# Local attention in steps of two key-value heads, their products alternating on halves of the TensorE array

### What is the reference?

```python
def relative_bias(rel, table):
    return jnp.moveaxis(table[rel_bucket(rel)].astype(jnp.float32), -1, 0)[None]

def sink_attention(q, k, v, bias, valid, sinks):
    n_blk, _, n_q, n_k = bias.shape
    bias = bias.reshape(n_blk, SWA_KV_HEADS, SWA_REP, n_q, n_k)
    s = jnp.einsum('bnqgrd,bnkgd->bngrqk', q, k).astype(jnp.float32) * (SWA_HEAD_DIM ** -0.5) + bias[None]
    s = jnp.where(valid[None, :, None, None], s, NEG_INF)
    sink = sinks.astype(jnp.float32).reshape(1, 1, SWA_KV_HEADS, SWA_REP, 1, 1)
    m = jnp.maximum(jnp.max(s, axis=-1, keepdims=True), sink)
    p = jnp.exp(s - m)
    p = p / (jnp.sum(p, axis=-1, keepdims=True) + jnp.exp(sink - m))
    return jnp.einsum('bngrqk,bnkgd->bnqgrd', p.astype(v.dtype), v)
...
def trunk(x, past_len, cache_lat, cache_rope, cache_k, cache_v, P):
...
    for layer in range(DEPTH):
        x = x + FFN_RES * swiglu(rms_norm(x, P['ffn_norm1'][layer]), P['ffn1_w_gate'][layer],
                                 P['ffn1_w_up'][layer], P['ffn1_w_down'][layer])
        h = rms_norm(x, P['mix_norm'][layer])
...
            q = h @ P['swa_w_q'][bl]
            if cache_k is None:
                o = swa_prompt(q, kv_k, kv_v, P['rel_bias'], P['swa_sinks'][bl])
            else:
                w_c = cache_k.shape[1]
                k_all = jnp.concatenate([cache_k, kv_k], axis=1)
                v_all = jnp.concatenate([cache_v, kv_v], axis=1)
                kpos = jnp.arange(past_len - w_c, past_len + s_)
                o = swa_step(q, k_all, v_all, pos, kpos, P['rel_bias'], P['swa_sinks'][bl])
            y = o @ P['swa_w_o'][bl]
        x = x + y
```

### What was edited?

The 32 prompt tasks become 16 steps and the 16 sampled tasks 8 steps. A step takes the two key-value heads of a pair, one in partitions 0 to 63 and one in 64 to 127. All 24 steps run in one pipeline with the scores three ahead. The score products of the two heads alternate, one on the lower and one on the upper rows of the array; the value products alternate between the two halves of its columns. In the sampled steps the scores are made for each stream apart, into 64 partitions of PSUM each. VectorE's operations cover both heads at once, and the normalisation is one product with a broadcast factor in place of one operation for each block. The transposed probabilities of a step fill two PSUM banks, of which there is one set instead of two alternating banks. The value transposes, those of the prompt and those of the new sampled frames, are moved into the query projection, after its groups 7 and 11. The probabilities lie in the memory of a tensor that is free at this time, and the cached values have a semaphore apart from the cached keys.

```diff
-    w_pt = spare[:, 2048:3072].rearrange("p (s k n) -> p s k n", s=2, k=2)
+    w_p = plain[:, 0:12 * (BAND + 1)].rearrange("p (s r k) -> p s r k", s=3, r=4)
+    w_pt = plain[:, 2320:4368].rearrange("p (s k n) -> p s k n", s=2, k=2)
...
-    NW = (SEQ // CHUNK) * KVH
-    NSW = (NB // 2) * KVH
-
-
-    WO_TURNS = {6 + 2 * j: (U("swao", 0), j) for j in range(3)} | {18 + 2 * j: (U("swao", 1), j) for j in range(3)}
+    NW = (SEQ // CHUNK) * 2
+    NSW = (NB // 2) * 2
+    NPAIR = NW + NSW
+    WO_TURNS = {3 + j: (U("swao", 0), j) for j in range(3)} | {9 + j: (U("swao", 1), j) for j in range(3)}
 
     def w_keys(n):
         return CHUNK * (min(n, 2) + 1)
+    def w_rows(p):
+        return 2 * 2 if p < NW else 2
+    def w_cols(p):
+        return w_keys(p // 2) if p < NW else SKEYS
...
-        def scores(t):
-            n, g = t // KVH, t % KVH
-            rows = lot(g % 2, HD)
-            if t >= 4:
-                pe.wait_ge(b_s, t - 3)
-            k0, kn = CHUNK * max(0, n - 2), w_keys(n)
-            for rp in range(2):
-                q = wq_p[rows, g // 2, n, 2 * rp:2 * rp + 2, :].rearrange("p r q -> p (r q)")
-                last = nc.tensor.matmul(psa[:, t % 4, rp * BAND:rp * BAND + kn], q, kv[rows, g // 2, k0:k0 + kn], start=True, stop=True)
+            if g == 7:
+                pe.wait_ge(n_std, 2 * (SUM_OF[N_SWA] + 1))
+                for j in range(4):
+                    for odd in range(2):
+                        first = P * j + CHUNK * odd
+                        n = min(P, SEQ - first)
+                        for g2 in range(2):
+                            last = nc.tensor.transpose(psb[0:n, j, (2 * odd + g2) * P:(2 * odd + g2 + 1) * P], kv[:, 2 + g2, first:first + n], ident[:, :])
+                    last.then_inc(v_tr, 1)
+            if g == 11:
+                pe.wait_ge(v_out, 8)
+                for bp in range(NB // 2):
+                    for b2 in range(2):
+                        new = slice(SEQ + (2 * bp + b2) * SQ, SEQ + (2 * bp + b2 + 1) * SQ)
+                        for g2 in range(2):
+                            last = nc.tensor.transpose(psb[0:SQ, bp, (2 * b2 + g2) * P:(2 * b2 + g2 + 1) * P], kv[:, 2 + g2, new], ident[:, :])
+                    last.then_inc(v_tr, 1)
+        def scores(p):
+            if p >= 2:
+                pe.wait_ge(b_s, p - 1)
+            banks = 2 * (p % 2)
+            if p < NW:
+                n, g2 = p // 2, p % 2
+                k0, kn = CHUNK * max(0, n - 2), w_keys(n)
+                for rp in range(2):
+                    for e in range(2):
+                        q = wq_p[lot(e, HD), g2, n, 2 * rp:2 * rp + 2, :].rearrange("p r q -> p (r q)")
+                        last = nc.tensor.matmul(psa[:, banks + e, 256 * rp:256 * rp + kn], q, kv[lot(e, HD), g2, k0:k0 + kn], start=True, stop=True)
+            else:
+                bp, g2 = (p - NW) // 2, p % 2
+                if g2 == 0:
+                    pe.wait_ge(wk_ins[bp % 2], 32 * (bp // 2 + 1))
+                    pe.wait_ge(wk_new, 2 * (bp + 1))
+                for b2 in range(2):
+                    for e in range(2):
+                        q = wq_s[lot(e, HD), g2, 2 * bp + b2, :, :].rearrange("p r q -> p (r q)")
+                        last = nc.tensor.matmul(psa[lot(b2, HD), banks + e, 0:SKEYS], q, w_kc[lot(e, HD), 2 * (bp % 2) + b2, g2, :], start=True, stop=True)
             last.then_inc(b_mm, 1)
 
-        def turn(t):
-            n = t // KVH
-            pe.wait_ge(b_nrm, 3 * (t + 1))
-            if t >= 2:
-                pe.wait_ge(b_ptd, t - 1)
+        def turn(p):
+            pe.wait_ge(b_nrm, 2 * p + 2)
+            if p:
+                pe.wait_ge(b_ptd, p)
             else:
-                pe.wait_ge(v_out, 2 * (t + 1))
-            for i, (c0, kn, _, _) in enumerate(w_parts(n)):
-                for rp in range(2):
-                    last = nc.tensor.transpose(psb[0:kn, t % 2, (2 * i + rp) * P:(2 * i + rp + 1) * P], w_p[:, t % 3, rp, 1 + c0:1 + c0 + kn], ident[:, :])
+                pe.wait_ge(b_vn, NB // 2)
+            if p < NW:
+                for i, (c0, kn, _, _) in enumerate(w_parts(p // 2)):
+                    for j in range(4):
+                        last = nc.tensor.transpose(psb[0:kn, i, lot(j, P)], w_p[:, p % 3, j, 1 + c0:1 + c0 + kn], ident[:, :])
+            else:
+                for e in range(2):
+                    nc.tensor.transpose(psb[0:SQ, 1, lot(e, P)], w_p[:, p % 3, e, 1 + WIN:1 + SKEYS], ident[:, :])
+                for e in range(2):
+                    last = nc.tensor.transpose(psb[:, 0, lot(e, P)], w_p[:, p % 3, e, 1:1 + WIN], ident[:, :])
             last.then_inc(b_tr, 1)
 
-        def values(t):
-            n, g = t // KVH, t % KVH
-            e, bank = g % 2, 2 + (t // 2) % 2
-            pe.wait_ge(b_ptd, t + 1)
-            if t == 0:
+        def values(p):
+            bank = 2 + p % 2
+            pe.wait_ge(b_ptd, p + 1)
+            if p >= 2:
+                pe.wait_ge(b_out, p - 1)
+            else:
                 pe.wait_ge(v_out, 8)
-            if e == 0 and t >= 4:
-                pe.wait_ge(b_out, t // 2 - 1)
-            parts = w_parts(n)
-            for i, (c0, kn, odd, tile) in enumerate(parts):
-                last = nc.tensor.matmul(psb[lot(e, HD), bank, 0:2 * P], w_v[0:kn, odd, tile, g * HD:(g + 1) * HD],
-                                        w_pt[0:kn, t % 2, i, :], start=i == 0, stop=i == len(parts) - 1)
+            if p < NW:
+                g2, parts = p % 2, w_parts(p // 2)
+                for i, (c0, kn, odd, tile) in enumerate(parts):
+                    for e in range(2):
+                        last = nc.tensor.matmul(psb[lot(e, HD), bank, 0:2 * P], w_v[0:kn, odd, tile, lot(2 * g2 + e, HD)],
+                                                w_pt[0:kn, p % 2, i, lot(e, 2 * P)], start=i == 0, stop=i == len(parts) - 1)
+            else:
+                bp, g2 = (p - NW) // 2, p % 2
+                if g2 == 0:
+                    pe.wait_ge(wv_ins[bp % 2], 32 * (bp // 2 + 1))
+                for b2 in range(2):
+                    for e in range(2):
+                        nc.tensor.matmul(psb[lot(e, HD), bank, lot(b2, HD)], w_vc[2 * (bp % 2) + b2][:, lot(2 * g2 + e, HD)],
+                                         w_pt[:, p % 2, 0, e * P + b2 * HD:e * P + (b2 + 1) * HD], start=True, stop=False)
+                    for e in range(2):
+                        last = nc.tensor.matmul(psb[lot(e, HD), bank, lot(b2, HD)], w_new(bp)[:, b2 * 256 + (2 * g2 + e) * HD:b2 * 256 + (2 * g2 + e + 1) * HD],
+                                                w_pt[0:SQ, p % 2, 1, e * P + b2 * HD:e * P + (b2 + 1) * HD], start=False, stop=True)
             last.then_inc(b_pv, 1)
         pe.wait_ge(proj_out, PROJ_BASE["end"])
-        for t in range(3):
-            scores(t)
-
-        pe.wait_ge(n_std, 2 * (SUM_OF[N_SWA] + 1))
-        for j in range(4):
-            for odd in range(2):
-                first = P * j + CHUNK * odd
-                n = min(P, SEQ - first)
-                for g2 in range(2):
-                    last = nc.tensor.transpose(psb[0:n, j, (2 * odd + g2) * P:(2 * odd + g2 + 1) * P], kv[:, 2 + g2, first:first + n], ident[:, :])
-            last.then_inc(v_tr, 1)
-        for t in range(NW):
-            if t + 3 < NW:
-                scores(t + 3)
-            turn(t)
-            if t:
-                values(t - 1)
-        values(NW - 1)
-
-
-        def s_scores(t):
-            bp, g = t // KVH, t % KVH
-            rows = lot(g % 2, HD)
-            if g == 0:
-                pe.wait_ge(wk_ins[bp % 2], 64 * (bp // 2 + 1))
-                pe.wait_ge(wk_new, 2 * (bp + 1))
-                for b2 in range(2):
-                    for g2 in range(2):
-                        if b2 == 0 and g2 == 0 and bp:
-                            pe.wait_ge(b_vn, bp)
-                        new = slice(SEQ + (2 * bp + b2) * SQ, SEQ + (2 * bp + b2 + 1) * SQ)
-                        last = nc.tensor.transpose(psa[0:SQ, 3, (2 * b2 + g2) * P:(2 * b2 + g2 + 1) * P], kv[:, 2 + g2, new], ident[:, :])
-                last.then_inc(v_tr, 1)
-            if t >= 3:
-                pe.wait_ge(b_s, NW + 2 * (t - 2))
-            q = wq_s[rows, g // 2, 2 * bp:2 * bp + 2, :, :].rearrange("p b r q -> p (b r q)")
-            for b2 in range(2):
-                last = nc.tensor.matmul(psa[:, t % 3, b2 * SKEYS:(b2 + 1) * SKEYS], q, w_kc[rows, 2 * (bp % 2) + b2, g // 2, :], start=True, stop=True)
-            last.then_inc(b_mm, 1)
-
...
+        for p in range(3):
+            scores(p)
+        for p in range(NPAIR):
+            if p + 3 < NPAIR:
+                scores(p + 3)
+            turn(p)
+            if p:
+                values(p - 1)
+        values(NPAIR - 1)
 
     def act_window(act):
...
+        def exps(p):
+            act.wait_ge(b_stats, p + 1)
+            st = w_stat[:, p % 3, :]
+            for j in range(w_rows(p)):
```

(228 more changed lines are left out.)

55 lines of the change are left out of this document (14 added, 41 removed).

### What does the profiler show before the change?

The page is one execution under the profiler, slowest core; times in us unless marked ns, Lnnn a source line. Parts: engine busy times, 40 slices in busy tenths (PEclk is TensorE's granted clock), DMA queues, the critical chain, the costliest instruction groups (busy, mean ns, idle before and its releaser), DMA issues.

```text
span 2689.5 us, 42307 instructions
## 1 busy us (share of the span) xinstructions
PE 2610.2 (97%) x16432; PEld 2424.4 (90%) x16432; DVE 1196.9 (45%) x2408; ACT 774.4 (29%) x1526; POOL 843.4 (31%) x476
## 2 busy tenths in 40 slices
PE   6999999999999999999999999999999999999997
PEld 6999999985667999999999999999954789999997
DVE  6434344663364544344364343435343344434344
ACT  4221222332264322222234222222243223221223
POOL 4332433451010333433334333233311034333432
PEclk9999999998999999999999999999955599999998
DMA  4222223244232132222214222221210212222211
GB/s 152 79 70 70 87 68 94 77 160 139 91 101 65 56 95 71 79 68 87 70 32 137 71 70 75 66 93 47 87 48 0 87 56 88 77 70 70 85 55 39
DMA packets 73069, 210.66 MB, mean 78 GB/s; under 512 B 8336, under 2 KB 22704, under 8 KB 72336
## 3 DMA queue, kind: packets, MB, share of 16 engines
q1 hardware_dynamic: 72976, 209.42, 24.4%
HBM read 191.09 MB, written 18.30 MB: 78 GB/s over the span
## 4 chain that ended last, share of the span: by engine, by line
PE 91%; DVE 4%; issue 2%; ACT 1%; POOL 1%; DMA 1%; SPq 0%; DVEq 0%; ACTq 0%; POOLq 0%
PE psa L330 17%; PE psa L331 17%; PE psa L332 17%; PE psb L330 9%; PE psb L331 9%; PE psb L332 9%; PE psb L1327 2%; PE psa L1302 2%; PE psa L1079 1%; PE psb L1098 1%; DVE split L411 1%; PE psb L952 1%; PE psb L1314 1%; PE psa L921 1%; PE psb L1086 1%
## 5 line engine op out<-in xcount | busy, mean ns | idle before, releaser
L330 PE MATMUL psa<-split,wa 128*128 128x320 f32 (+1 forms) x3120 | 967.3, 310 | 42.8 <-DVE split L411 20.4
L331 PE MATMUL psa<-split,wa 128*128 128x320 f32 (+1 forms) x3104 | 956.7, 308 | 0.0
L332 PE MATMUL psa<-split,wa 128*128 128x320 f32 (+1 forms) x3104 | 956.4, 308 | 0.0
L330 PEld LDWEIGHTS psa<-split,wa 128*128 128x128 f32 x3120 | 587.6, 188 | 48.3 <-DVE split L411 20.4
L317 POOL TENSOR_TENSOR wa<-raw,wa 128x1024 fp32r<-128x1024 f32 x211 | 503.3, 2406 | 378.6 <-ACT wa L309 378.6
L317 POOL TENSOR_TENSOR wb<-raw,wb 128x1024 fp32r<-128x1024 f32 (+1 forms) x99 | 235.0, 2374 | 1191.6 <-ACT wb L309 1191.6
L331 PEld LDWEIGHTS psa<-split,wa 128*128 128x128 f32 x3104 | 583.7, 188 | 1.3 <-issue 0.4
L332 PEld LDWEIGHTS psa<-split,wa 128*128 128x128 f32 x3104 | 583.8, 188 | 0.0
L608 DVE SCALAR_TENSOR_TENSOR xs<-psb,xs 128x320 f32<-128x320 f32 x736 | 349.6, 488 | 275.2 <-PE psb L332 275.2
L330 PE MATMUL psb<-acts,wb 128*128 128x320 f32 x1408 | 435.3, 309 | 1.1 <-DVE xs L608 0.9
L332 PE MATMUL psb<-acts,wb 128*128 128x320 f32 x1408 | 433.0, 308 | 0.0
(11 more groups left out here) (197 smaller groups left out, 2343.4 us busy)
## 6 DMA issues: line engine op xcount, KB each, us to landing
raw<-in_w SPq DMA_DIRECT2D x310, 512.0 KB, 3.9
park<-xs SPq DMA_DIRECT2D x2, 2560.0 KB, 9.0
xs<-park SPq DMA_DIRECT2D x2, 2560.0 KB, 9.1
work<-in_c_latT SPq DMA_DIRECT2D x8, 512.0 KB, 3.7
work<-in_c_lat SPq DMA_DIRECT2D x8, 512.0 KB, 3.6
xs<-in_x SPq DMA_DIRECT2D x2, 1280.0 KB, 8.6
y_out<-xs SPq DMA_DIRECT2D x8, 320.0 KB, 3.1
work<-q_park SPq DMA_DIRECT2D x16, 128.0 KB, 2.4
```

Source lines behind the costliest of these rows:

```text
L330: nc.tensor.matmul(ps, w[0], xx[1], start=first, stop=False)
L331: nc.tensor.matmul(ps, w[1], xx[0], start=False, stop=False)
L332: return nc.tensor.matmul(ps, w[0], xx[0], start=False, stop=last)
```

### How long did it take before?

| | |
|---|---|
| median of 3 runs | 2684.28 us |
| range of these runs | 2683.87 to 2692.4 us |
| the profiled execution, its span | 2689.5 us |
| TensorE matmul busy | 2610.2 us, 97% |
| VectorE busy | 1196.9 us, 45% |
| ScalarE busy | 774.4 us, 29% |
| GpSimd busy | 843.4 us, 31% |
| TensorE's share of the chain that ended last | 91% |
| granted TensorE clock, 40 slices, in tenths | `9999999998999999999999999999955599999998` |

### What happened to the run time?

The kernel now needs 3.3% less time.

The changed kernel took 2595.26 us, the median of four runs (2589.25 to 2601.76), against 2684.07 us for the kernel before beside it. The ratio is 0.9666, with a 95% interval of 0.9644 to 0.9689: 89 us faster. The profiled execution has a span of 2590.3 us, 99.2 us shorter than that of the kernel before, whose profiled execution was the longest of its four.

The account below looks back on a forecast made before the run. The prediction took TensorE at its lower clock as the bound; 50 us (prompt), 21 us (sampled) and 2 to 3 us (one pipeline) gave about 72 us off, 2612 us. With a possible clock rise it predicted 2608 us, range 2565 to 2645.

Parts of the forecast that it names:

- Bound by TensorE at its lower clock.: Where the change acts: granted clock 0.50, TensorE busy all of a 25 us stretch, VectorE and ScalarE only 9.57 and 9.90.
- The halves run together: Prompt steps: two heads' products on different array halves overlap, so a pair costs 5.8 us instead of 9.4, saving 50 us.
- No product of the trace does this.: Trace of the kernel before: no products alternate on row or column halves, so their running together was an assumption; no size.
- can add to it: Local attention: the granted clock might hold at 1.00, bringing the time near 2573 us; two chances in five, a mixture possible.
- The forecast's sum without the clock: Prompt part 50 us, sampled pairs 21 us and one pipeline 2 to 3 us: about 72 us off, 2612 us.
- A sampled pair falls from 6.8 to about 4.1 us.: Sampled part: two tasks joined in one step take about 4.1 us instead of 6.8, eight times, saving 21 us.
- If only one of the two kinds overlaps, the gain is 25 to 45 us.: Score and value products: should just one kind overlap on array halves, the kernel gains only 25 to 45 us.
- Fuller use of the array might hold the clock.: Local attention: as in the earlier prompt attention with 96-row scores, a fuller array might keep the clock at 1.00.
- The 2 to 3 us for the single pipeline: Between the prompt and sampled parts: running all steps in one pipeline saves 2 to 3 us.
- VectorE and ScalarE at 3.8 us for a step at the higher clock: Prompt steps: if the clock holds at 1.00, these two engines set a pair's time, some 3.8 us.
- The exposed copies of the single transpose buffer: Slower case: halves run one after the other, copies between transposes cost about 0.5 us in 24 steps, 2695 us; slower 0.04.

### Why was the prediction right, and what it had wrong?

The main cause of the 89 us is that products of two heads on different halves of the TensorE array run at the same time: at the granted clock of 0.50 (1.2 GHz) a step for two heads took 5.59 us in place of 9.40. With this the clock also came back to 1.00 (2.4 GHz) for half of the local attention, which is worth less here, since gaps came with it. Local attention took 195.3 us before, at a mean clock of 0.52, and 99.5 us after, at 0.76; the kernel went from 2684.07 to 2595.26 us.

An estimate parts the two. In the changed kernel TensorE is busy for 36.8 us of local attention at the clock of 1.00 and for 40.8 us at 0.50. A full prompt step is 3.04 us of TensorE work at 1.00 and 5.59 at 0.50, 1.84 times as much. So all of it at 0.50 would be 40.8 + 1.84 x 36.8, some 108 us, for the 99.5 us that were measured, gaps included: about 80 of the 89 us need no rise of the clock, and about 9 are what its rise brought net of the gaps.

Point by point:

- **"Bound by TensorE at its lower clock."** Right. With all prompt overlap taken out of the changed kernel, a step took 9.22 us at the clock of 0.50, two tasks of the kernel before 9.40 us, and the kernel 2665.33 us.
- **"The halves run together"**, called an assumption because no product of the kernel before did so. Right for both kinds. At the lower clock the scores of two heads took 1.59 us and the values 2.10 us, what one head's took before, 1.57 and 2.09; a step took 5.59 us for a predicted 5.8. The Trainium skill, on the page "TensorE: Matmul & The Clock Gate", section "Part 3: Packing small matmuls — row/col tiling", has small products on different tiles of the array run concurrently; by that rule the pair costs one product's time, and the trace agrees, 2.10 us for eight value instructions of two heads against 2.09 us for four of one. The same section says that products start strictly in program order; the changed kernel with its score products grouped does not fit it, since two products of one half and then two of the other took 0.86 us, like alternating ones. Where the page and the run differ, the run decides.
- **"No product of the trace does this."** That was a misreading, and it made an assumption of what could be read. Lines of the kernel before, ahead of its sampled part (L1327 values, L1368 scores):

```profile
2072.60 4.25 PE L1327 MATMUL psb<-spare 128*64 128x256 f32 x8
2076.77 1.02 PE L1362 MATMUL psa<-ident,kvt 128*16 128x128 f32 x4
2077.72 2.29 PE L1368 MATMUL psa<-work,xs 64*128 64x144 f32 x12
```

The twelve instructions are the scores of three tasks, on lower, upper and lower rows. They take 2.29 us where three tasks in a row would take 3.75, 1.25 each: two of them ran together. The eight are the values of two heads, first one half of the columns and then the other, and take 4.17 us to the next start, twice 2.09: grouped, they did not. Both results of the grouping experiments stand in these three lines.
- **The clock "can add to it", two chances in five, or a mixture.** The mixture came. In the profile of the changed kernel the clock was 1.00 in half of the stretch. The forecast's sum without the clock took 72 us off; by the estimate above, about 80 came off without it, and the clock added some 9. So the point of 2608 us, 13 us too high, was short on both sides.
- **"A sampled pair falls from 6.8 to about 4.1 us."** Too little: it fell to 3.28 us, at the lower clock. The eight score instructions of two heads and two streams, on four quarters of the array, took 0.69 us, where four of one head took 1.25 before. Over eight pairs this is 6 to 7 us, most of what the sum without the clock was short of.
- **"If only one of the two kinds overlaps, the gain is 25 to 45 us."** Too small. With the value products grouped, so that the scores alone overlapped, the kernel took 2615.91 us, 75 us less than the kernel before beside it, since the clock came back there too (0.79 over local attention).
- **"Fuller use of the array might hold the clock."** This guess for why the clock should rise fits what order alone did. In the changed kernel with values grouped, the scores of both heads together gave 2620.38 us and a clock of 0.76 in local attention; putting the transposes between the two heads' scores gave 2665.33 us and 0.51. In the kernel before, putting the scores of two heads together and nothing else gave 2636.48 us against 2688.36, with the clock at 1.00 for 46 us on end. It is not the only way up: twice, one of seven runs of the unchanged kernel had a mean clock of 0.98 and took 2641.45 and 2634.57 us, about the time with paired scores. So the kernel before seems to stand near an edge, and with the scores of two heads together it was over it in all four runs. That the fuller array is what does it is not shown: paired scores also leave TensorE short idle times, and fewer changes between kinds of product, and neither was varied alone.
- **The worth of each part.** Each time is set against the median of the kernel before beside it. The new steps, the single pipeline and the moved transposes, without overlap in the prompt part, took 2665.33 us against 2688.36, 23 us less. With the overlap of scores, and the clock that comes with it, it was 2620.38 us against 2691.38, 71 us less, a further 48. With the overlap of values too it was 2600.44 us in the same set, a further 20. The forecast had the values' overlap at 29 us (2.1 us in each of some 14 pairs), and the scores' at 22, since it gave no share to the clock in the sum. The 2 to 3 us for the single pipeline were too small: the 23 us hold also the sampled scores of two streams, which still overlap in that run, 0.68 us for four instructions in place of 1.25, some 9 us over 16 tasks.
- **VectorE and ScalarE at 3.8 us for a step at the higher clock.** Near, and right in kind. Steps were 3.08 to 3.39 us from start to start where nothing disturbed them. In 45 us on end at the clock of 1.00, with GpSimd's splits later, ScalarE was busy 43.19 us, TensorE 38.41 and VectorE 37.46: of the two engines that were forecast to set the step, ScalarE is the one that is hardly ever idle there.
- **What the prediction did not see.** Three gaps of 3.1 to 4.7 us on TensorE, which end with the normalisation. GpSimd's weight splits stand before the sink copies that the maxima wait for, and beside a split two of the three normalisations took 2.14 and 2.37 us in place of 0.95. The clock falls with each gap. It had fallen once before without one: from 1946.8 to 1956.7 us it was 0.50, and no gap ahead of that was longer than 1.55 us. With the splits one step later in GpSimd's order the kernel took 2582.22 us, against 2600.44 us for the changed kernel with its scores grouped, which was timed beside it and has the same local attention to 1 us.
- **The exposed copies of the single transpose buffer**, the way to the slower side at 2695 us. They did not come: the profile puts every gap ahead of a group of transposes in the prompt part down to the normalisation, none to ScalarE's copies.

A last fall of the clock was not tried: in the changed kernel TensorE is idle for 4.26 us at 2018 us, before the last streams' scores, whose cached keys are only requested at 2018.60 us, behind value loads requested at 2017.74. The clock is 0.50 from there to the end of local attention. That the order of these loads causes it is read from the trace only.

### What carries over to other kernels?

A stretch with a granted clock of 0.50 and TensorE busy all the time can be worth more than its busy time says: here the clock alone was 50 us in two runs of the kernel before. Small products of half height or half width, issued next to one another for different halves, take the time of one, and can bring the clock back with it. After such a gain look for the gaps of a few microseconds on TensorE: here they were followed by up to 10 us at half clock, once by 20. And before calling an overlap an assumption, look for a place in the old trace, at the start of a pipeline for instance, where two such products already stand side by side.

### What did the runs show of the hardware?

- Halves of the rows and halves of the columns differ. Score products (64 rows of the array) overlapped even when both products of one half were issued before both of the other: 0.86 us for the four at the clock of 1.00 in either order. Value products (64 columns) overlapped only when alternating: 1.16 us alternating, 2.30 us grouped.
- Quarters of the array run together as well: eight score instructions of 64 rows and 64 columns, for two heads and two streams, took 0.69 us at the clock of 0.50.
- TensorE busy nearly all the time did not bring the clock up: in the kernel before it was 0.50 from about 1950 us to the end of local attention, with TensorE busy 189.87 of 195.30 us. With the scores of two heads together it was 1.00 for 46 us on end, with TensorE busy 41.66 us of them.
- An operation of VectorE with two inputs in SBUF, 128x768 in float32, took 0.95 us alone and 2.14 and 2.37 us beside a GpSimd operation of 128x1024, also of two inputs in SBUF, which took 2.35 us. It ended 0.8 us after the GpSimd operation both times, about its own length. One of the same size that reads PSUM and SBUF took 0.93 us, started at 1957.35 us, while such a GpSimd operation ran from 1957.17 to 1959.52. The Trainium skill, on the page "GPSIMD Engine Reference", section "1. Specifications", says that GpSimd's interfaces to SBUF are shared with VectorE, with contention when VectorE has two inputs there; the trace agrees.
